# Running up to four passes of an expert through its gate-up weights, then through its down weights

**Profiler page.** The page is one execution under the profiler, slowest core; times in us unless marked ns, Lnnn a source line. Parts: engine busy times, 40 slices in busy tenths (PEclk is TensorE's granted clock), DMA queues, the critical chain, the costliest instruction groups (busy, mean ns, idle before and its releaser), DMA issues.

```text
span 1224.9 us, 29071 instructions
## 1 busy us (share of the span) xinstructions
PE 1011.9 (83%) x11021; PEld 516.1 (42%) x11022; DVE 302.7 (25%) x808; ACT 206.3 (17%) x389; POOL 7.5 (1%) x19
## 2 busy tenths in 40 slices
PE   5999999988979798977787878686878686877675
PEld 1558778754434343433242433333334242323332
DVE  0665755372212111111111211111202111111011
ACT  2211351041101111111010111111111111101001
POOL 1000000000000000000000000000000000000000
PEclk9999999999989999889888989899989999989887
DMA  8965677678597989999999999999999999999996
GB/s 356 371 246 200 242 274 274 265 289 357 202 426 311 425 349 425 428 427 424 426 426 427 426 426 426 426 427 427 427 425 428 428 425 426 425 428 428 425 425 274
DMA packets 63147, 462.15 MB, mean 377 GB/s; under 512 B 6168, under 2 KB 8260, under 8 KB 29424
## 3 DMA queue, kind: packets, MB, share of 16 engines
q1 hardware_dynamic: 60960, 460.15, 91.1%
q10 hardware_dynamic: 2112, 1.38, 0.4%
q0 software_dynamic: 48, 0.26, 0.1%
HBM read 460.72 MB, written 1.05 MB: 377 GB/s over the span
## 4 chain that ended last, share of the span: by engine, by line
PE 59%; DMA 33%; issue 5%; ACT 2%; DVE 1%; SPq 0%; ACTq 0%; DVEq 0%
DMA places<-in_w_down 28%; PE ps L1521 21%; PE ps L1203 11%; PE ps L1546 9%; DMA places<-in_w_gate_up 5%; PE ps L1269 3%; PE ps L1484 3%; PE ps L1493 3%; PE ps L1299 2%; PE ps L1516 1%; PE ps L1530 1%; ACT work L734 1%; PE ps L1235 1%; PE ps L1408 1%; PE ps L1473 1%
## 5 line engine op out<-in xcount | busy, mean ns | idle before, releaser
L1521 PE MATMUL ps<-places,featT 128*32 128x512 f32 x3136 | 403.6, 666 | 59.3 <-DMA places<-in_w_gate_up 59.3
L1521 PEld LDWEIGHTS ps<-places,featT 128*32 128x32 f32 x3136 | 108.2, 119 | 312.4 <-issue 218.6
L1546 PE MATMUL ps<-places,work 128*32 128x256 f32 x3136 | 182.6, 381 | 22.9 <-ACT work L734 12.5
L1546 PEld LDWEIGHTS ps<-places,work 128*32 128x32 f32 x3136 | 95.3, 110 | 98.2 <-ACT work L734 24.0
L731 ACT ACTIVATE featT<-featT 128x256 f32<-128x256 f32 x49 | 20.4, 417 | 641.3 <-DVE featT L1152 641.3
L1203 PE MATMUL ps<-featT,places 128*128 128x256 f32 x480 | 107.1, 381 | 0.6 <-DVE featT L819 0.6
L1516 PE MATMUL ps<-work,a_row 96*32 96x512 bf16 x196 | 21.8, 430 | 99.7 <-issue 99.4
L1152 DVE TENSOR_SCALAR featT<-ps 128x256 f32<-128x256 f32 x49 | 20.8, 424 | 325.9 <-PE ps L1521 325.9
L1203 PEld LDWEIGHTS ps<-featT,places 128*128 128x128 f32 x480 | 90.0, 190 | 14.7 <-issue 1.5
L1163 DVE TENSOR_TENSOR sh_row<-ps,g_row 128x256 f32<-128x256 f32 x49 | 20.8, 424 | 265.4 <-PE ps L1546 265.4
L1484 PEld LDWEIGHTS ps<-a_row,modacc 128*128 128x128 bf16 x1200 | 61.2, 97 | 48.0 <-issue 46.0
(11 more groups left out here) (230 smaller groups left out, 679.3 us busy)
## 6 DMA issues: line engine op xcount, KB each, us to landing
places<-in_w_gate_up SPq DMA_DIRECT2D x128, 2048.0 KB, 27.1
places<-in_w_down SPq DMA_DIRECT2D x127, 1024.0 KB, 22.7
places<-in_w_in SPq DMA_DIRECT2D x10, 2048.0 KB, 14.8
places<-in_w_ada SPq DMA_DIRECT2D x8, 2048.0 KB, 10.9
places<-in_w_ada SPq DMA_DIRECT2D x8, 1024.0 KB, 13.7
places<-in_w_o SPq DMA_DIRECT2D x2, 2048.0 KB, 10.2
places<-in_w_conv_out SPq DMA_DIRECT2D x1, 2048.0 KB, 8.1
places<-in_w_attn_out SPq DMA_DIRECT2D x1, 2048.0 KB, 8.0
```

Source lines behind the costliest of these rows:

```text
L1521: ins = pe.matmul(gu_part(g), xg[:, k, :], w[:, :, columns(g)], start=False, stop=(k == KC - 1), skip_group_check=True)
L1546: ins = pe.matmul(ps[group_rows(g), YB, 0:COLS], actT[:, at:at + SLOTS], w[:, c % 2, columns(g)], start=(c == 0), stop=(c == KC - 1), skip ...
```

**Timings so far.**

- time, median of 3 runs: 1229.24 us (1228.01 to 1231.13)
- profiled execution: 1226.61 us, span 1224.9 us
- PE busy: 1011.9 us (83%)
- DVE busy: 302.7 us (25%)
- ACT busy: 206.3 us (17%)
- DMA: 462.15 MB, mean 377 GB/s
- chain that ended last: PE 59%, DMA 33%, issue 5%, ACT 2%, DVE 1%
- gate-up matmuls (L1521): x3136, 403.6 us busy, 59.3 us idle before them for DMA
- down matmuls (L1546): x3136, 182.6 us busy, 22.9 us idle before them
- passes of all turns: 49

**Task.**

```python
gates = softmax(top_val)                       # top 4 of 32 experts per token
def expert_block(e, tok, g):                   # tokens routed to expert e
    xb = xt[tok]
    gu = xb @ w_gate_up[e] + b_gate_up[e]      # (1024 x 2048)
    x_glu = minimum(gu[:, :1024], 7.0)
    x_lin = clip(gu[:, 1024:], -7.0, 7.0)
    act = x_glu * sigmoid(1.702 * x_glu) * (x_lin + 1)
    y = act @ w_down[e] + b_down[e]            # (1024 x 1024)
    return y * g                               # added to the token's row
```

**Patch.**

`rounds` now runs up to four passes of an expert through the gate-up part (`gate_up_pass`), then the same passes through the down part (`down_pass`). The activations of up to four passes are kept in `act_slots`; ScalarE copies one of them to `act_v` ahead of its down pass. The scatter stands at the head of the down pass, the transposes of `sg` at its end. SP counts `w_used` in the new order, with `downs_before` beside `units_before`. In the sorted order turns 2, 3 and 4 are light ones, the heaviest expert has turn 5, and the last turns are 30, of the fourteenth heaviest, and 31, of the lightest.

```diff
@@ -364,17 +371,19 @@
             for e in range(EXPERTS - last, EXPERTS):
                 body(e, 0)
 
-        def rounds(eng, count, body):
+        def rounds(eng, count, gate_up, down):
+
 
             with eng.Fori(0, 2) as h:
-                with eng.If(count > h * (MOST // 2 * SLOTS)):
-                    with eng.Fori(0, 2) as q:
-                        lo = eng.snap(h * (MOST // 2 * SLOTS) + q * (MOST // 4 * SLOTS))
-                        with eng.If(count > lo):
-                            with eng.Fori(0, 2) as r:
-                                at = eng.snap(lo + r * SLOTS)
-                                with eng.If(count > at):
-                                    body(at)
+                with eng.If(count > h * (BATCH * SLOTS)):
+                    for body in (gate_up, down):
+                        with eng.Fori(0, 2) as q:
+                            lo = eng.snap(h * (BATCH * SLOTS) + q * (BATCH // 2 * SLOTS))
+                            with eng.If(count > lo):
+                                with eng.Fori(0, 2) as r:
+                                    at = eng.snap(lo + r * SLOTS)
+                                    with eng.If(count > at):
+                                        body(at, q * (2 * COLS) + r * COLS)
 
         def alone_last(e):
             return e >= EXPERTS - 2
...
@@ -450,15 +459,17 @@
                             front_slot_free(place // 2)
                     else:
 
-                        if u % HALF == 0:
+                        was_unit = (u + HALF) % EX_UNITS
+                        if was_unit in (0, HALF, GU_UNITS):
                             if first == 1:
                                 sp.wait_ge(units_before_ready, 1)
                             was = turn - 2 if u < HALF else turn - 1
                             was = sp.snap(was) if not fixed else was
-                            before_it = sp.value_load(units_before[0:1, bass.ds(was, 1)] if not fixed
-                                                      else units_before[0:1, was:was + 1], min_val=1,
+                            table = downs_before if was_unit == GU_UNITS else units_before
+                            before_it = sp.value_load(table[0:1, bass.ds(was, 1)] if not fixed
+                                                      else table[0:1, was:was + 1], min_val=1,
                                                       max_val=1 + EX_UNITS * EXPERTS * MOST)
-                            sp.reg_mov(used, before_it + (HALF if u < HALF else 0))
+                            sp.reg_mov(used, before_it + (was_unit if was_unit < GU_UNITS else 0))
                         if first >= 2 and u == 0:
                             this = sp.snap(turn) if not fixed else turn
                             e = sp.value_load(order[0:1, bass.ds(this, 1)] if not fixed else order[0:1, this:this + 1],
@@ -479,7 +490,7 @@
                             sp.dma_start(dst[:, 1:2, :], src[:, 1:2, :]).then_inc(last_landed, 16)
                         else:
                             sp.dma_start(dst, src).then_inc(done, 16)
-                    if u % HALF < HALF - 1 and (first > 1 or first == 1 and u >= HALF):
+                    if u % HALF not in (1, HALF - 1) and (first > 1 or first == 1 and u >= HALF) or first >= 1 and u == HALF + 1:
                         sp.reg_add(used, used, 1)
 
...
@@ -725,23 +736,32 @@
             n = act.alloc_register("act_pass")
             act.reg_mov(n, 1)
 
-            def one_pass():
+            m = act.alloc_register("act_down_pass")
+            act.reg_mov(m, 1)
+
+            def gate_up_pass():
                 v = act.snap(n)
                 act.wait_ge(glu_ready, v)
                 act.activation(sig, glu, ACT.Sigmoid, scale=ALPHA).then_inc(sig_ready, 1)
                 evacuate_gather(v + 1)
+                act.reg_add(n, n, 1)
+
+            def down_pass(s):
+                v = act.snap(m)
+                act.wait_ge(act_ready, v)
+                act.activation(act_v, act_slots[:, bass.ds(s, COLS)], ACT.Copy).then_inc(act_fetched, 1)
                 act.wait_ge(act_T, v)
                 act.activation(actT, ps[:, GU, 0:256], ACT.Copy).then_inc(actT_ready, 1)
                 act.wait_ge(sg_T, v)
                 act.activation(sgT, ps[:, TURN, 0:T], ACT.Copy).then_inc(sgT_ready, 1)
-                act.reg_add(n, n, 1)
+                act.reg_add(m, m, 1)
 
             def expert(first, group):
                 turn = act.snap(first + group * 3)
                 if first == 1:
                     act.wait_ge(turns_known, 1)
                 count = act.value_load(counts[0:1, bass.ds(turn, 1)])
-                rounds(act, count, lambda at: one_pass())
+                rounds(act, count, lambda at, s: gate_up_pass(), lambda at, s: down_pass(s))
 
             act.wait_ge(routed, 1)
             turns(act, expert)
...
@@ -1099,11 +1119,14 @@
                 sort_step(dve.match_replace(keys, sorted16[:, 0:8], keys, lowest))
                 sort_step(dve.max(sorted16[:, 8:16], keys))
 
-            pairs = turn_keys[:, 2:EXPERTS].rearrange("p (n a) -> p n a", a=2)
-            half = EXPERTS // 2 - 1
-            sort_step(dve.tensor_scalar(pairs[:, :, 0], least16[:, 1:half + 1], -1.0, None, ALU.mult))
-            sort_step(dve.tensor_copy(pairs[:, 0:half - 1, 1], most16[:, 0:half - 1]))
-            sort_step(dve.tensor_scalar(pairs[:, half - 1:half, 1], least16[:, 0:1], -1.0, None, ALU.mult))
+
+            pairs = turn_keys[:, 4:EXPERTS - 2].rearrange("p (n a) -> p n a", a=2)
+            half = EXPERTS // 2 - 3
+            sort_step(dve.tensor_scalar(turn_keys[:, 2:4], least16[:, 1:3], -1.0, None, ALU.mult))
+            sort_step(dve.tensor_scalar(pairs[:, :, 0], least16[:, 3:half + 3], -1.0, None, ALU.mult))
+            sort_step(dve.tensor_copy(pairs[:, :, 1], most16[:, 0:half]))
+            sort_step(dve.tensor_copy(turn_keys[:, EXPERTS - 2:EXPERTS - 1], most16[:, half:half + 1]))
+            sort_step(dve.tensor_scalar(turn_keys[:, EXPERTS - 1:EXPERTS], least16[:, 0:1], -1.0, None, ALU.mult))
             sort_step(dve.tensor_scalar(counts[:, 2:EXPERTS], turn_keys[:, 2:EXPERTS], 5, None, ALU.arith_shift_right))
             sort_step(dve.tensor_scalar(order[:, 2:EXPERTS], turn_keys[:, 2:EXPERTS], EXPERTS - 1, None,
                                         ALU.bitwise_and))
...
@@ -1116,7 +1139,15 @@
             sort_step(dve.memset(key_row[:, 0:EXPERTS], 0.0))
             sort_step(dve.tensor_tensor_scan(sort_row[:, EXPERTS:2 * EXPERTS], sort_row[:, 0:EXPERTS],
                                              key_row[:, 0:EXPERTS], 0.0, ALU.add, ALU.add))
-            dve.tensor_scalar(units_before, sort_row[:, EXPERTS:2 * EXPERTS], EX_UNITS, 1 - EX_UNITS, ALU.mult, ALU.add)\
+
+            sort_step(dve.tensor_scalar(turn_passes, turn_passes, -1.0, None, ALU.add))
+            sort_step(dve.tensor_scalar(turn_passes, turn_passes, BATCH - 1, None, ALU.bitwise_and))
+            sort_step(dve.tensor_scalar(downs_before, sort_row[:, EXPERTS:2 * EXPERTS], EX_UNITS, 1 - DN_UNITS, ALU.mult,
+                                        ALU.add))
+            sort_step(dve.tensor_scalar(sort_row[:, EXPERTS:2 * EXPERTS], sort_row[:, EXPERTS:2 * EXPERTS], EX_UNITS,
+                                        1 - EX_UNITS, ALU.mult, ALU.add))
+            dve.scalar_tensor_tensor(out=units_before, in0=turn_passes, scalar=float(-DN_UNITS),
+                                     in1=sort_row[:, EXPERTS:2 * EXPERTS], op0=ALU.mult, op1=ALU.add)\
                .then_inc(units_before_ready, 1)
 
 
...
@@ -1147,8 +1182,8 @@
                 then_lo = dve.snap(next_lo, min_val=1, max_val=T + 1 - SLOTS)
                 dve.wait_ge(gathered, v)
                 build_onehot(then_e, bass.ds(then_lo, SLOTS))
-                build_scatter(e, bass.ds(at + 1, SLOTS))
-                dve.wait_ge(w_used, v * EX_UNITS - DN_UNITS)
+                dve.reg_add(units, units, GU_UNITS)
+                dve.wait_ge(w_used, dve.snap(units))
                 dve.tensor_scalar(glu, ps[:, GU, 0:COLS], LIMIT, None, ALU.min).then_inc(glu_ready, 1)
                 dve.tensor_scalar(lin, ps[:, GU, COLS:BANK], LIMIT, -LIMIT, ALU.min, ALU.max).then_inc(lin_ready, 1)
                 dve.wait_ge(glu_ready, v)
@@ -1157,11 +1192,19 @@
                    .then_inc(prod_ready, 1)
                 dve.wait_ge(prod_ready, v)
                 dve.wait_ge(sig_ready, v)
-                dve.tensor_tensor(act_v, lin, sig, ALU.mult).then_inc(act_ready, 1)
+                dve.tensor_tensor(act_slots[:, bass.ds(s, COLS)], lin, sig, ALU.mult).then_inc(act_ready, 1)
                 pick_expert(then_e)
-                dve.wait_ge(w_used, v * EX_UNITS)
+                dve.reg_add(n, n, 1)
+
+            def down_pass(e, at):
+                v = dve.snap(m)
+
+                dve.wait_ge(sgT_ready, v)
+                build_scatter(e, bass.ds(at + 1, SLOTS))
```

(47 more changed lines are left out.)

**Outcome.** The edit cost 8.8% of the run time.

The changed kernel takes 1336.65 us (median of 6 runs, 1329.97 to 1339.56), the kernel before, beside it, 1227.3 us. The ratio is 1.0882, with a 95% interval of 1.0866 to 1.0898: 109 us slower, far outside the range of 1203 to 1228 us. The profiled execution has a span of 1328.2 us, against 1224.9 us.

The account below looks back on a forecast made before the run. The stream of expert weights was taken to bind; gains of about 19.5 us, less about 1.5 us in the last turn, 1 us for the sort and perhaps 1 us of stalls, gave net 16 us: 1213 us, range 1203 to 1228.

Parts of the forecast that it names:

- The bound: From 480 us to the last turn the stream of expert weights binds, DMA at 425 to 427 GB/s, share 1.01.
- The gaps: Second set of loops and skipped branches each turn: 1 to 2 us more, mostly absorbed; about 1.5 us shows in the last turn.
- the slack of about 2 us a turn: PE's waits for gate-up weights after 300 us, 59.3 us in all, expected to take most of the added gaps.
- The strongest rival: Gaps and lower clock over 4 us a turn; PE sets pace, 2 us lost in some 20 turns; 1245 us; slower 0.12.
- The gain from early release: Gate-up places freed earlier in three-pass turns: first DMA hole gives 7 us, other holes 12.4 us; about 19.5 us.
- The order: Two light turns let PE catch up before the heaviest expert; with early release the other holes go, 12.4 us.
- the later holes: DMA time lost against full share: 4.4 and 2.8 us between 370 and 410 us, 5.2 us between 450 and 470 us.

**Why the prediction was wrong.**

**The main cause.** The kernel got slower because every expert now walks the loops over its passes twice, once for gate-up and once for down. With both parts put back into one walk, and the new order, the copy and the moved transposes kept, it took 1235.73 us instead of 1336.65 us: 101 of the 109 us. That edit also ended the running of several passes in a row, but most of the loss lies where there are none: the 17 turns of one pass ahead of the last turn took 3.74 us more each with two walks than with one, 64 us of the 92 us between the two traces. The walk costs in three ways. TensorE idles some 2.3 us in each of 32 turns while its sequencer steps through skipped branches (73.6 us). Behind that gap the granted clock falls, to 0.65 over the first down pass of a turn where it was 1.00, so that the down matmuls take 478 ns on the mean instead of 381 ns (59 us). And ScalarE loads a table in each pass ahead of the copy of the activations; with that copy on VectorE the kernel took 1301.04 us, 34 us less, part of it again in faster down matmuls. TensorE had about 70 us of slack, its waits for weights, and needed some 100 us more than that.

**The bound.** The prediction said that the stream of expert weights binds, with DMA at a share of 1.01. That was right for the kernel before (its windows from 480 us to the last turn show 424 to 427 GB/s) and did not survive the change: TensorE's waits for weights, 59.3 us ahead of the gate-up matmuls and 10.4 us ahead of the down matmuls, went to zero.

**The gaps, the step that failed.** It put the second walk at an estimated 1 to 2 us a turn, plus the copy and the later transposes with no price, and let the slack of about 2 us a turn take most of it. Measured were 2.3 us of issue (1.9 us in turns of two or three passes, within the estimate, and 2.7 us in turns of one), 1.8 us of slower down matmuls (59.1 us over 32 turns), and 1.8 us of waits between engines (58.4 us over 32), near 6 us a turn; the slack was 2.2 us a turn. The term that was left out of the sum is the clock: the gap was charged for its own length only. Two runs show the link. In the kernel in which only the turns of several passes walked twice, the down matmuls took 3.66 us in all 18 turns without the second walk, and 5.02 to 5.90 us in the first down pass of 13 of the 14 turns with it. And with a loop of skipped code added to TensorE alone, in the kernel with one walk, the down matmuls took 5.12 us behind a gap of 1.34 us; but of 17 such gaps of 1.33 to 1.39 us only 8 had slow matmuls behind them, so what decides in the single case stays open. The table load was left out of the sum too.

**The strongest rival.** It named this very mechanism, added gaps and a lower clock, at over 4 us a turn and 1245 us, with a chance of 0.12. The mechanism was right and its size short: about 6 us a turn, and the time is 92 us beyond it. Its count of about 20 turns that lose time was near: against the kernel before, the 17 turns of one pass ahead of the last turn are 3.75 us longer each and the three of three passes 12.3 us each, 101 us in 20 turns, while the 11 turns of two passes, which held 55 us of the slack of about 70 us, are only 0.8 us longer each. It took 2 us a turn where about 5 us came.

**The gain from early release, 19.5 us.** None of it came. The third gate-up pass of the first heavy turn was forecast for 313 us instead of 322.5 us (its own terms give 294.17 + 2 × 8.67 = 311.5 us); it began at 323.51 us. The turn itself began at 302.64 us, 8.5 us later than before: 6.2 us because the turn ahead of it had the gap and slow matmuls, and 2.3 us because that one, too, began later; its gate-up passes took 11.2 and 9.7 us from start to start, not 8.7 us, since each waits for the next pick by VectorE (16.0 us in 17 waits) and the first ran slow. The down places then come free only in the third down pass; what SP waits for down matmuls to free a place rose from 121.6 to 424.7 us in all. From 300 to 600 us the DMA share was 0.81, against 0.91 before. What the release would bring without the slower PE was not measured: the kernel meant for it, with turns of one pass straight through and the copy on VectorE, was slowed by fetches of code to 1456.45 us.

**The order.** Two more light turns ahead of the heaviest expert were to help to close the later holes. The order alone, in the kernel before, took 1227.88 us, ratio 1.000 (0.999 to 1.001); the holes moved with the heavy turns and stayed, 5.8 and 5.4 us.

**Right in kind.** Between 300 us and the last turn the kernel before loses 27.4 us of DMA in three heavy turns; that was all there was to win there, and the second walk has its price in each of 32 turns.

**What to carry to other kernels.**

When a loop with runtime conditions is split in two, count what is paid once per walk (skipped branches on every engine, a table load for each new block) against the slack per turn of the engine that stands next to the bound, and look for what that engine does right behind the new gap: here its matmuls slowed down by 1.8 us behind a gap of 2.3 us. A gain that occurs in three turns does not pay for a cost in thirty-two. And copies of a loop body to save a walk are not free either: look at the instruction queue's packets in the page.

**What the runs showed of the hardware that was not expected.**

- Skipped code is dear in gaps and in what they do to the clock. With a gap of 1.9 us ahead of the scatter, the 64 matmuls of the first down pass took 5.02 to 5.90 us in 13 of 14 turns, in the same execution in which they took 3.66 us in all 18 turns without the gap. A loop on TensorE alone, with a skipped body and two rounds, took 1.33 to 1.39 us, and in 8 of 17 cases the matmuls behind it were slow.
- Code size has an edge. With the down and gate-up bodies written twice in a turn, the instruction queue moved 134 packets (2.20 MB) and not 18 (0.29 MB), and gaps between turns reached 23.2 us, where they had been 3.5 us at most in the changed kernel. Each gap of more than 3.5 us had one to six of the packets in it or within 1 us ahead of it. The issue between turns came to 286.0 us in all, against 94.8 us in the kernel before: 191 of the 256 us by which that run was slower.
- With the down passes in loops of their own, ScalarE loads a table ahead of each of them, 1.28 us each, even where it has run nothing but copies since the load of the down pass before: 49 loads before, 98 after the split.
